# A hybrid encoder trunk on one core: all attention weights transposed by VectorE and DRAM instead of partly by TensorE

**Trace summary.** The page is one execution under the profiler, slowest core; times in us unless marked ns, Lnnn a source line. Parts: engine busy times, 40 slices in busy tenths (PEclk is TensorE's granted clock), DMA queues, the critical chain, the costliest instruction groups (busy, mean ns, idle before and its releaser), DMA issues.

```text
span 1213.3 us, 17525 instructions
## 1 busy us (share of the span) xinstructions
PE 1196.5 (99%) x5768; PEld 975.7 (80%) x5768; DVE 704.4 (58%) x1078; ACT 442.9 (37%) x801; POOL 830.9 (68%) x597
## 2 busy tenths in 40 slices
PE   8999999999999999999999999999999999999997
PEld 6887888788878887788888778887888798777886
DVE  6786327633753385687658842584257435649753
ACT  6434523541454236100253463245314531450011
POOL 4787377738772976688749863875488549857881
PEclk9999999999999999999999999999999999999999
DMA  6334534443353336474244362526152615265621
GB/s 237 111 111 128 153 104 113 140 132 121 95 163 107 121 104 175 151 263 156 78 159 138 97 176 78 163 72 189 69 168 84 195 52 156 92 185 206 235 80 70
DMA packets 119950, 164.60 MB, mean 136 GB/s; under 512 B 73696, under 2 KB 77536, under 8 KB 119520
## 3 DMA queue, kind: packets, MB, share of 16 engines
q1 hardware_dynamic: 97104, 119.56, 31.7%
q10 hardware_dynamic: 22800, 44.46, 11.7%
HBM read 122.05 MB, written 25.17 MB: 121 GB/s over the span
## 4 chain that ended last, share of the span: by engine, by line
PE 92%; DVE 4%; issue 1%; DMA 1%; ACTq 1%; ACT 1%; POOLq 0%; POOL 0%; DVEq 0%; SPq 0%
PE proj L1282 54%; PE proj L1391 10%; PE turn L1536 4%; PE score L1536 3%; PE score L1446 2%; PE mbank L1463 2%; PE obank L1463 2%; PE score L1447 2%; PE turn L1456 2%; PE mbank L1536 2%; PE obank L1536 2%; PE proj L1300 1%; PE obank L1482 1%; DVE yl L1190 1%; PE score L1414 1%
## 5 line engine op out<-in xcount | busy, mean ns | idle before, releaser
L513 POOL TENSOR_TENSOR wl<-raw_w,wh 128x512 fp32r<-128x512 f32 x350 | 503.1, 1458 | 35.3 <-POOL wh L504 31.7
L1282 PE MATMUL proj<-hh,wh 128*128 128x512 f32 x1016 | 401.0, 395 | 0.5 <-DVE big L1217 0.5
L504 POOL TENSOR_SCALAR wh<-raw_w 128x1024 fp32r<-128x1024 f32 x176 | 215.5, 1224 | 271.5 <-issue 95.1
L1282 PE MATMUL proj<-hh,wl 128*128 128x512 f32 x1016 | 396.5, 390 | 0.0
L1282 PE MATMUL proj<-hl,wh 128*128 128x512 f32 x1016 | 395.9, 390 | 0.0
L1282 PEld LDWEIGHTS proj<-hh,wl 128*128 128x128 f32 x1016 | 190.7, 188 | 40.4
L1282 PEld LDWEIGHTS proj<-hh,wh 128*128 128x128 f32 x1016 | 190.8, 188 | 40.3 <-issue 1.3
L1282 PEld LDWEIGHTS proj<-hl,wh 128*128 128x128 f32 x1016 | 191.0, 188 | 38.4
L628 ACT ACTIVATE six<-big 128x512 f32<-128x512 f32 x23 | 14.4, 627 | 197.5 <-DVE big L1217 194.2
L1028 DVE TENSOR_TENSOR group<-big,group 128x512 f32<-128x512 f32 x24 | 37.5, 1612 | 71.8 <-ACT big L726 71.5
L1068 DVE CUSTOM_DVE_ANT_0 six<-score,lmask 128x512 f32<-128x512 f32 x64 | 42.6, 683 | 57.7 <-PE score L1447 57.7
(11 more groups left out here) (251 smaller groups left out, 1985.8 us busy)
## 6 DMA issues: line engine op xcount, KB each, us to landing
raw_w<-weights SPq DMA_DIRECT2D x174, 512.0 KB, 3.3
gate_scratch<-gstage ACTq DMA_DIRECT2D x48, 256.0 KB, 2.4
six<-gate_scratch ACTq DMA_DIRECT2D x16, 768.0 KB, 4.6
big<-big ACTq DMA_DIRECT2D x64, 128.0 KB, 3.7
yh<-yh ACTq DMA_DIRECT2D x64, 128.0 KB, 2.4
big<-turn_scratch SPq DMA_DIRECT2D x64, 128.0 KB, 3.2
turn_scratch<-w SPq DMA_DIRECT2D x8, 512.0 KB, 4.3
turn_scratch<-group SPq DMA_DIRECT2D x8, 512.0 KB, 3.3
```

Of the source, the lines that this page charges most:

```text
L504: pool.tensor_scalar(wh[:, slot, :, :], src, 1.0, 1.0, ALU.mult, ALU.mult).then_inc(pool_high.sem, 1)
L513: ins = pool.tensor_tensor(wl[:, slot, half, :], src[:, half, :], wh[:, slot, half, :].bitcast(F32), ALU.subtract)
L1282: last = pe.matmul(dst, a[:, slot, k, :], b[:, k, :], start=(k == 0 and a is wh and b is hh), stop=(k == KT - 1 and a is wl))
```

**Old kernel.**

- time, median of 3 runs: 1215.34 us (1215.09 to 1216.57)
- profiled execution: 1215.17 us, span 1213.3 us
- granted TensorE clock, mean: 0.998
- TensorE matmul busy: 1196.5 us, 99% of the span
- VectorE busy: 704.4 us, 58%
- ScalarE busy: 442.9 us, 37%
- GpSimd busy: 830.9 us, 68%
- TensorE's share of the chain that ended last: 92%
- DMA packets; of them under 512 B: 119950; 73696

**Reference program.**

```python
def hybrid_layer(x, layer, ...):
    h = rms_norm(x, norm_g)
    proj = jnp.einsum('bsd,dc->bsc', h, w_in)
    ...
    # A: gated linear attention, forward and backward, 4 heads
    ...
    # B: 4 heads, two score maps each
    s = jnp.einsum('bhtqd,bhtkd->bhtqk', qblk, k) * scale
    p = jax.nn.softmax(s, axis=-1)
    w = p[:, :, 0] - lam * p[:, :, 1]
    o_b = jnp.einsum('bhqk,bhke->bhqe', w, v)
    ...
    # C: 8 heads, a union of dilated windows; masks weighted by how many patterns hold a key
    s = jnp.where(valid, s, -1e30)
    p = jnp.exp(s - lse[..., None])
    o = jnp.einsum('bhrnql,bhrnld->bhrnqd', p, vb)
    ...
    y = jnp.stack([y_a, y_b, y_c], axis=2)          # each times silu of its gate
    z = jnp.einsum('bsgw,gwd->bsgd', y, w_branch)
    mixed = jnp.sum(gates * z, axis=2)
    return x + jnp.einsum('bsd,de->bse', mixed, w_out)
```

**Patch.** All 12 units go by VectorE and DRAM. ScalarE scales one block of the unit, VectorE combines it with the second block (B only) and transposes it in 32x32 blocks into a buffer that two units share; there are three such buffers. The queries of a pair of blocks are interleaved: one block holds the even tokens of 256, the other the odd ones, so the score matmuls read their stationary operand with a stride of two, the mask table is laid out for that, and the store to DRAM and the four loads back move longer runs. SyncE issues six sends and six returns per head group among the weight loads. TensorE's transposes and ScalarE's copies of them are gone, the first value product moves behind the last score step, and the final product of VectorE in C is one operation instead of five. In B's second unit the maxima of the third score step are taken before the two operations on mixer A's output.

```diff
-VIA = list(range(4,8))
-BY_PE = [u for u in range(12) if u not in VIA]
-PAIRS = len(VIA) // 2
+UNITS = 12
+PAIRS = UNITS // 2
+PAIR_BUFFERS = 3
+ROWS_AHEAD = 2 * P + 1
...
+def query_block(t, b):
+
+    first = 2 * P * (b // 2) + b % 2
+    return t[:, first:first + 2 * P - 1:2]
...
-            return t.rearrange("p n s -> p (n s)").rearrange("p (c k n j) -> p k c n j", c=4, k=QB, n=2)[:, :, :, n, :]
-
-        def paired(t):
-
-            return t.rearrange("p k s -> p (k s)").rearrange("p (m k e) -> p m k e", m=2, k=QB)
+            return t.rearrange("p n s -> p (n s)").rearrange("p (c k j n) -> p k c j n", c=4, k=QB, n=2)[:, :, :, :, n]
+
+        def by_pair(t):
+
+            return t.rearrange("p k s -> p (k s)").rearrange("p (m a e) -> p m a e", m=2, a=4)
+
+        def keys_of(t, k):
+
+            return t.rearrange("p k s -> p (k s)").rearrange("p (a k e) -> p a k e", a=8, k=QB)[:, :, k, :]
+
+        def in_eighths(t):
+
+            return t.rearrange("p (a e) -> p a e", a=8)
 
         def pair_buffer(m):
 
-            return group[:, 8:10, :] if m == 1 else w
-
-        def by_token(t, b):
-
-            pair = t[:, 2 * P * (b // 2):2 * P * (b // 2) + 2 * P]
-            return pair.rearrange("p (a n j) -> p a n j", a=4, n=2)[:, :, b % 2, :]
-
-        def tokens(t, b):
-
-            return t[:, P * b:P * b + P].rearrange("p (a j) -> p a j", a=4)
-
-        def weights_used(G, u):
-
-            return turned_32.at(G, VIA.index(u) + 1) if u in VIA else w_ready.at(G, BY_PE.index(u) + 1)
-
-        def w_free(G, u):
-
-            if u in VIA:
-                m = VIA.index(u) // 2
-                return sent[m - 2].at(G, 16) if m >= 2 else turn_done.at(G, len([n for n in BY_PE if n < u]))
-            return turn_done.at(G, BY_PE.index(u - 2) + 1)
+            return (w, pair_spare[:, 0, :, :], pair_spare[:, 1, :, :])[m % PAIR_BUFFERS]
...
-                sp.dma_start(turned_d[m, :, :, :].rearrange("x p j -> p x j"), pair_buffer(m)[:, :, :].rearrange("p n s -> p (n s)").rearrange(
-                    "p (x j) -> p x j", j=64)).then_inc(sent[m].sem, 16)
+                sp.dma_start(turned_d[m, :, :], pair_buffer(m)[:, :, :].rearrange("p n s -> p (n s)")).then_inc(sent[m].sem, 16)
 
             def bring(G, m):
 
-                u = VIA[2 * m]
-                if u == 4:
+                if m == 2:
                     sp.wait_ge(*c_parts.at(G, 1))
                     apart(sp)
+                if m == 4:
+                    sp.wait_ge(*out_done.at(G, 3))
+                    apart(sp)
                 sp.wait_ge(*sent[m].at(G, 16))
-                weights = paired(wt1 if u < 8 else wt)
+                weights = by_pair(wt1 if m in (2, 3) else wt)
                 for c in range(4):
-                    sp.dma_start(weights[32 * c:32 * c + 32, u % 4 // 2, :, :].rearrange("i k (a j) -> i (k a) j", j=64),
-                                 turned_d[m, QB * c:QB * c + QB, :, :].rearrange("x (a i) j -> i (x a) j", i=32)).then_inc(back.sem, 16)
+                    sp.dma_start(weights[32 * c:32 * c + 32, m % 2, :, :],
+                                 turned_d[m, :, :].rearrange("(a i) (c e) -> i c a e", a=4, c=4)[:, c, :, :]).then_inc((back_b if m < 2 else back_c).sem, 16)
...
+                        if j == 13:
+                            send(L * NG + i, 0)
+                            bring(L * NG + i, 0)
+                        if j == 14:
+                            send(L * NG + i, 1)
+                            send(L * NG + i, 2)
+                            bring(L * NG + i, 1)
+                            send(L * NG + i, 3)
+                            bring(L * NG + i, 2)
                         if j == 15:
-                            send(L * NG + i, 0)
-                    send(L * NG + i, 1)
-                    bring(L * NG + i, 0)
-                    bring(L * NG + i, 1)
+                            send(L * NG + i, 4)
+                            bring(L * NG + i, 3)
+                    send(L * NG + i, 5)
+                    bring(L * NG + i, 4)
+                    bring(L * NG + i, 5)
...
-                    def turned(u):
-                        act.wait_ge(*turn_done.at(G, BY_PE.index(u) + 1))
-                        if u == 8:
-                            act.wait_ge(*out_done.at(G, 3))
-                        part = wt[:, :, u * P:u * P + P] if u < 4 else paired(wt)[:, u % 4 // 2, :, u % 2 * P:u % 2 * P + P]
-                        act.activation(part, turn[u % 2][:, :].rearrange("p (k q) -> p k q", k=QB),
-                                       ACT.Copy).then_inc(wt_ready.sem, 1)
-
                     def scale(u):
 
                         j = 2 * u if u < 4 else u + 4
-                        act.wait_ge(*rs_ready.at(G, VIA.index(u) + 1))
+                        act.wait_ge(*rs_ready.at(G, u + 1))
                         act.activation(probs[:, j % 4, :], probs[:, j % 4, :], ACT.Copy, scale=rs[:, j:j + 1]).then_inc(scaled.sem, 1)
...
+                        scale(u)
                         if u == 0:
                             high_parts(1)
                             act.wait_ge(*out_done.at(G, 1))
                             act.activation(mbank[:, :], obank[:, :], ACT.Square).then_inc(sq_done.sem, 1)
                             act.activation(sq_high, obank[:, :], ACT.Square).then_inc(sq_high_done.sem, 1)
-                        turned(u)
-                        if u == 0:
                             copy_high(1)
                             tanh_gate(2, "cg")
                         if u == 1:
                             copy_low(1)
                         if u >= 2:
                             merge_gate(u - 2)
+                    scale(4)
+                    exp(10)
+                    scale(5)
+                    exp(11)
+                    scale(6)
+                    exp(12)
+                    scale(7)
+                    exp(13)
+                    merge_gate(2)
+                    scale(8)
+                    exp(14)
+                    scale(9)
+                    exp(15)
+                    scale(10)
+                    scale(11)
...
-                    def weights(u):
-                        if u < 4:
-                            if u >= 2:
-                                dve.wait_ge(*w_free(G, u))
-                            a, c = 2 * u, 2 * u + 1
-                            dve.wait_ge(*exp_done.at(G, c + 1))
-                            grp.did(dve.reciprocal(rs[:, a:a + 2], sums[:, a:a + 2]))
-                            grp.last()
-                            grp.did(dve.tensor_scalar(rs[:, c:c + 1], rs[:, c:c + 1], sc[:, 2:3], None, ALU.mult))
-                            grp.did(dve.tensor_scalar(w[:, u % 2, :], probs[:, a % 4, :], rs[:, a:a + 1], None, ALU.mult))
-                            grp.last()
-                            dve.scalar_tensor_tensor(w[:, u % 2, :], probs[:, c % 4, :], rs[:, c:c + 1], w[:, u % 2, :],
-                                                     ALU.mult, ALU.add).then_inc(w_ready.sem, 1)
-                        else:
-                            j = u + 4
-                            dve.wait_ge(*exp_done.at(G, j + 1))
-                            grp.did(dve.reciprocal(rs[:, j:j + 1], sums[:, j:j + 1]))
-                            grp.last()
-                            dve.tensor_scalar(probs[:, j % 4, :], probs[:, j % 4, :], rs[:, j:j + 1], None, ALU.mult).then_inc(w_ready.sem, 1)
 
                     def inverse(u):
...
                     def turn_32(u):
                         j = 2 * u if u < 4 else u + 4
-                        dve.wait_ge(*scaled.at(G, VIA.index(u) + 1))
+                        dve.wait_ge(*scaled.at(G, u + 1))
                         if u < 4:
-                            dve.wait_ge(*rs_ready.at(G, VIA.index(u) + 1))
+                            dve.wait_ge(*rs_ready.at(G, u + 1))
                             grp.did(dve.scalar_tensor_tensor(probs[:, j % 4, :], probs[:, (j + 1) % 4, :], rs[:, j + 1:j + 2], probs[:, j % 4, :],
                                                              ALU.mult, ALU.add))
                             grp.last()
-                        if u >= 2:
-                            dve.wait_ge(*w_free(G, u))
-                        dve.transpose(by_quarter(pair_buffer(VIA.index(u) // 2)[:, :, :], u % 2), probs[:, j % 4, :].rearrange("p (k c j) -> p k c j", k=QB, c=4)).then_inc(turned_32.sem, 1)
+                        if u % 2 == 0 and u // 2 >= PAIR_BUFFERS:
+                            dve.wait_ge(*sent[u // 2 - PAIR_BUFFERS].at(G, 16))
+                        dve.transpose(by_quarter(pair_buffer(u // 2)[:, :, :], u % 2), probs[:, j % 4, :].rearrange("p (k c j) -> p k c j", k=QB, c=4)).then_inc(turned_32.sem, 1)
 
                     dve.wait_ge(*b_parts.at(G, 1))
+                    inverse(0)
                     row_max(2)
                     row_max(3)
-                    weights(0)
```

(156 more changed lines are left out.)

16 lines of the change are left out of this document (removed).

**Estimate beforehand.** The prediction took TensorE to bound the kernel, its chain gapless in the score stage. Removing 3.5 us of transposes against 2.6 us of new waits per head group, times eight, gained 7 us: 1208 us, range 1195 to 1221.

**Effect.** Run time went up by 2.4%.

| | before | after |
|---|---|---|
| time, median of 6 runs each | 1215.28 us (1215.09 to 1216.57) | 1242.65 us (1240.54 to 1249.52) |
| ratio after / before | | 1.0235, 95% interval 1.0219 to 1.0251 |
| profiled execution, its span | 1215.17, 1213.3 us | 1249.52, 1247.7 us |
| mean granted TensorE clock, profiled | 0.998 | 0.986 |

The kernel became 27 us slower. The profiled execution of after is the longest of its six, so its spans come out a little large against the median.

What follows compares the result with a forecast made beforehand.

Steps and rivals of the forecast that it cites:

- TensorE's transposes were on its gapless chain: Score stage of a head group: removing eight groups of four transposes saves 3.5 us, 28 us over the eight head groups.
- the trips through DRAM are not on the path: Sends and returns of attention weights: 4.3 us out and 3.2 us back, now with longer runs, not on the path.
- the last pair turned 15 us before the second value product: Before the second value product: 22 filler steps and the first value product stand between, some 15 us.
- about 4 us to spare: At the first value product: nearer to its pair than the second, but with about 4 us to spare.
- the score stage: Per head group: 3.5 us of transposes removed against 2.6 us of new waits; 7 us gained over eight groups.
- 2.6 us of new waits in the loop: Loop releasing the scores: about 5.1 us a step against TensorE's 4.3, so 2 to 3 us of waits per group.
- the masked steps: Masked score steps: maximum plus transpose twice is under 3.5 us, so no wait there.
- The way to the other side: Score loop: steps stretch to 5.5 us and over, TensorE waits over 4 us per group, 1220 us; slower had chance 0.24.
- a slow combination: VectorE's combination in the score loop: 1.32 us or more beside GpSimd's work, helping stretch each step to 5.5 us and over.

**Why the prediction was wrong.**

It said 1208 us, 7 us faster, because TensorE's transposes were on its gapless chain and the round trips through DRAM were not. The kernel took 1242.65 us, 27 us more than before.

**The main cause: TensorE waits for attention weights that come back from DRAM too late.** With all transfers in place but no wait for them at the two value products, the kernel took 1208.3 us, 34.3 us less than the changed kernel and 7.0 less than before. In the profiled execution of the changed kernel the waits at the two value products are 27.9 us. More goes with them: some 8 us there are a second value product at half clock (below).

**The step that failed: "the trips through DRAM are not on the path".** The prediction took the landing times of the kernel before, 4.3 us out and 3.2 back. It had the last pair turned 15 us before the second value product and gave the first value product about 4 us to spare. In the third head group of the changed kernel 17.5 us pass between the last transpose of the last pair (365.91 us) and the value product that uses it (383.42): 4.2 until SyncE issues the send, 7.4 until it has landed, 5.8 for its return. For the pair before the first value product it is 12.6 us (352.34 to 364.90): 1.1, 7.05 and 4.4. Without the waits TensorE reaches the two products 13.0 and 10.4 us after these transposes. So the room was 2 us less than forecast for the last pair, and the trip took 17.5 and 12.6 us instead of 7.5. Three terms made the difference. The time until SyncE issues the send was put at nothing. The landing times of sends were read from a kernel with two round trips per head group and used for one with six. And 3.2 us is the landing of one load, while a pair comes back in four, issued one after another: from the first issue to the last landing this took 4.2 to 6.2 us in the kernel before already.

**What makes them late is an order and a load together.** SyncE issues in the order of its program: the first send stands behind a weight load that waits for GpSimd's split, so a pair turned at 342.18 goes out at 345.68, and it is as late, 3.5 us, in every head group. With this send alone put ahead of that load, the kernel took 1219.5 us, 23.1 us less; with the last send moved as well, 1220.2. From the late start on, six sends, six returns, weight blocks and the gate stores meet in 38 us, in which the 16 DMA engines are 0.88 busy and move 271 GB/s, against 0.64 and 195 in the same stretch before. The send of pair 1 goes out right behind a return and a weight block and takes 6.1 to 7.3 us to land, against 3.2 to 4.5 with the first send early. With half the bytes and the same late first send no wait for returns was left, and the kernel took 1207.0 us. So with half the bytes the late start costs nothing, and with the early start the full bytes still cost something: 1219.5 us is 11.2 above the kernel that does not wait for returns, and the second value product still waits. Moving only the last send, the lateness of which is the plainer one in the queue's rows (4.2 us), gained 3.7 us. Most of that lateness follows from the first send's: with the first alone moved, the last goes out 1.4 to 2.1 us after its pair is turned instead of 3.7 to 5.3.

The Trainium skill, page "DMA: Bandwidth & Descriptors", section "Issuing engines are not separate DMA queues", says that DMAs from whatever engine run on the same 16 DMA engines and interleave. This trace agrees: ScalarE's gate stores, whose number and size the change leaves alone, landed in a median of 2.4 us before and 4.3 after.

**What was right: the score stage, in its sum and partly by luck.** The prediction set 3.5 us of transposes per head group against 2.6 us of new waits in the loop from one score step to the next, 7 us in all over eight groups. Without the waits for returns the gain is 7.0 us. The waits in the loop are 18.3 us in total, 2.3 per group, and TensorE restarts slower behind each (the first score matmul takes 0.34 us to the next instead of 0.23). From the first score matmul to the end of the second value product the group takes 59.8 us without the waits for returns, against 60.2 to 60.3 before in six groups and 62.1 to 62.2 in the first of each layer. So six groups gain 0.4 to 0.6 us each, about half of the 0.9 that the prediction gave them, and two gain 2.3 to 2.4. What is larger in these two are waits of the kernel before, 1.8 us in each, which the prediction did not count as something to be won:

```profile
PE score L1446 <- ACT six L806: 2.1, 2, 1.1
PE turn L1456 <- DVE w L1102: 1.5, 2, 0.8
```

More than half of the waits in the loop, 9.6 us, are of a kind that the prediction had not named: a filler projection waits for the bank that VectorE's gate product (the SiLU of C) frees, and that product now stands behind the combination and the transpose of B's second unit. Another 3.5 us are at one of the masked steps, where the prediction had none.

**The way to the other side was named wrongly.** The prediction saw it in the same loop, with 1220 us, through a slow combination. The loop's waits were 18.2 to 18.4 us in every run and the combination took 1.09 us in the mean in the changed kernel, not 1.32 or more; the loss came from the part that had been put off the path in a short paragraph.

**The clock.** In the profiled execution the second value product took 5.3 to 6.5 us in four head groups and 3.6 in the others, and the mean clock in a 9 us stretch around two of these was 0.81 and 0.62, that is, part of it at 1.2 GHz (0.50 of the full clock from 385 to 387 us). Ahead of it TensorE had waited 2.1 and 3.1 us; behind waits of 1.5 us, in two other groups, it kept the full clock. Summed over the four groups this is 8.0 us. The clock also fell behind the wait at the first value product in three groups: from there to where TensorE is ready for the second it took 18.0 to 18.1 us instead of 16.4. In one of the three the second product still waited for its weights, so there this cost nothing. The Trainium skill, page "TensorE: Matmul & The Clock Gate", section "Part 1: The HAM clock gate", says that TensorE's clock has two levels, half and full, set by how busy it has been. The trace agrees: the granted clock is 1.00 or 0.50 throughout, and before the last 9 us of the kernel it is 0.50 only at the end of such waits and right behind them. What it costs at the median is not settled. With idle matmuls in front of the waits the clock rose to 0.996 and the time stayed (1244.7 us against 1242.7). Among the six runs of the changed kernel the two at 0.986 were the longest (1248.1 and 1249.5 us), but the one with 0.996 took 1243.6 and one with 0.991 took 1240.5. The idle matmuls also take time of their own where a wait is shorter than they are.

**What to carry to other kernels.**

A transfer that is hidden before a change is hidden for the traffic of before: when the change triples the round trips, count the bytes that meet in the stretch against what the DMA engines moved there, and do not reuse the landing times. Time a whole trip, from the last producer to the landing of its last part, and add what the issuing queue may hold it back. On a queue that issues in order, ask of each new entry what the entry in front of it waits for; here one send behind a weight load that waits for a third engine cost 23 us, and the lateness that shows most in the queue, that of the last send, was mostly a consequence. To find how much of a loss is one wait, let the consumer read data that is there already and keep all transfers: that gave the whole loss of this change in one run.

**What the runs showed of the hardware that was not expected.**

Interleaved queries, read by TensorE with a stride of two 4-byte elements, cost nothing that the trace shows: with them the second of two score matmuls, run back to back, takes 0.394 us in the pipeline against 0.392 before, and 0.23 us from one to the next in both. Whether the longer runs of the new store help is not shown: 512 KB went out in 3.1 us with the first send early, against a median of 4.3 us from the same buffer before, but the other pair of the kernel before, in equally short runs, landed in 3.3 us:

```profile
turn_scratch<-group SPq DMA_DIRECT2D x8, 512.0 KB, 3.3
```

The version with the first send early, whose second value product waits for DMA, scatters more: 1213.2 to 1231.3 us over ten runs, mean clock 0.998 in the shortest and 0.991 in the longest, where the kernel before stayed within 4.1 us over thirteen.
